# A decoder layer on eight cores: other places for four pieces of work around TensorE's waits

**Trace summary.** One profiled execution on the slowest core, in us unless ns is written; L12 is line 12 of the kernel. 1 busy time (PEld: TensorE's weight loads), 2 busy tenths in 40 slices (PEclk: granted clock), 3 DMA queues, 4 the chain that ended last, 5 costly groups with the idle time before them and its releaser, 6 DMA issues.

```text
span 298.1 us, 4849 instructions; the slowest of 8 cores (294.9 to 298.1 us)
## 1 busy us (share of the span) xinstructions
PE 277.7 (93%) x1790; PEld 202.7 (68%) x1790; DVE 234.4 (79%) x452; ACT 168.9 (57%) x285; POOL 30.8 (10%) x37
## 2 busy tenths in 40 slices
PE   0579999999999999999999999988999999999995
PEld 0469985778745886355665665654999997788832
DVE  3465789997699999997998889997477889766354
ACT  3567996984295154786894987851464435321011
POOL 2001667051004040000000000000000000000000
PEclk9999999999999999999999999999999999999999
DMA  6999979994048950999999999999989999999941
GB/s 150 304 324 320 258 285 342 296 345 167 4 160 318 306 200 29 356 319 328 332 345 334 352 351 345 351 340 346 329 301 336 321 334 340 345 344 343 349 157 35
DMA packets 13350, 85.26 MB, mean 286 GB/s; under 512 B 1548, under 2 KB 1804, under 8 KB 3984
## 3 DMA queue, kind: packets, MB, share of 16 engines
q1 hardware_dynamic: 12840, 83.83, 83.9%
q0 software_dynamic: 272, 1.05, 1.2%
q10 hardware_dynamic: 216, 0.09, 0.1%
HBM read 84.70 MB, written 0.26 MB: 285 GB/s over the span
## 4 chain that ended last, share of the span: by engine, by line
PE 65%; DVE 21%; DMA 4%; ACT 4%; issue 3%; SPq 1%; DVEq 0%; ACTq 0%
DVE wlo L1082 12%; PE bank L1224 12%; PE bank L1226 12%; PE bank L1225 12%; PE bank L1271 7%; PE bank L1572 6%; PE bank L1264 5%; DMA raw<-panel 4%; ACT whi L877 2%; PE bank L1243 2%; PE bank L1293 2%; PE bank L1297 2%; PE bank L1298 2%; PE bank L1496 1%; DVE prob L1069 1%
## 5 line engine op out<-in xcount | busy, mean ns | idle before, releaser
L1082 DVE TENSOR_TENSOR wlo<-raw,whi 128x1024 fp32r<-128x1024 f32 (+1 forms) x96 | 110.8, 1200 | 13.9 <-ACT whi L877 12.9
L877 ACT ACTIVATE whi<-raw 128x1024 fp32r<-128x1024 f32 (+1 forms) x96 | 94.4, 1035 | 4.9 <-PE bank L1226 3.1
L1271 PE MATMUL bank<-x_t,raw 128*128 128x66 f32 x352 | 55.1, 251 | 1.8 <-DVE xo_lo L1009 1.5
L1271 PEld LDWEIGHTS bank<-x_t,raw 128*128 128x128 f32 x352 | 51.9, 190 | 2.7 <-issue 2.5
L1224 PE MATMUL bank<-whi,xn_hi 128*128 128x256 f32 (+1 forms) x96 | 31.6, 329 | 13.2 <-DVE wlo L1073 11.1
L1224 PE MATMUL bank<-whi,xo_hi 128*68 128x512 f32 (+2 forms) x96 | 35.1, 369 | 0.0
L1226 PE MATMUL bank<-wlo,xo_hi 128*68 128x512 f32 (+2 forms) x96 | 33.9, 357 | 0.0
L1225 PE MATMUL bank<-whi,xo_lo 128*68 128x512 f32 (+2 forms) x96 | 33.9, 357 | 0.0
L1225 PE MATMUL bank<-whi,xn_lo 128*128 128x256 f32 (+1 forms) x96 | 31.1, 324 | 0.0
L1226 PE MATMUL bank<-wlo,xn_hi 128*128 128x256 f32 (+1 forms) x96 | 31.1, 324 | 0.0
L1224 PEld LDWEIGHTS bank<-whi,xn_hi 128*128 128x128 f32 x96 | 18.6, 194 | 15.1 <-issue 10.0
(11 more groups left out here) (208 smaller groups left out, 480.1 us busy)
## 6 DMA issues: line engine op xcount, KB each, us to landing
raw<-panel SPq DMA_DIRECT2D x71, 1024.0 KB, 10.4
raw<-panel SPq DMA_DIRECT2D x4, 512.0 KB, 11.7
x_tok<-x SPq DMA_DIRECT2D x4, 512.0 KB, 17.5
raw<-panel SPq DMA_DIRECT2D x2, 592.0 KB, 22.1
x_feat<-x_features SPq DMA_DIRECT2D x1, 1024.0 KB, 15.4
mem_feat<-mem_features SPq DMA_DIRECT2D x1, 1024.0 KB, 9.1
mem_tok<-mem POOLq DMA_DIRECT2D x1, 1024.0 KB, 14.4
x_feat<-x_features SPq DMA_DIRECT2D x2, 256.0 KB, 5.5
```

What stands on the lines that cost most here:

```text
L877: act.activation(whi[split_at[p] % N_SPLIT][:, sl], raw[place[p]][:, sl], ACT.Copy)\
L1082: dve.tensor_tensor(wlo[at][:, sl], raw[place[p]][:, sl], whi[at][:, sl], ALU.subtract)\
L1271: return pe.matmul(ps[:, c * UPR:(c + 1) * UPR], w[:, k, c * P:(c + 1) * P], x2_t[:, k, :], start=start, stop=stop)
```

**Timings so far.**

| | before |
|---|---|
| time, median of 3 runs | 299.89 us (299.77 to 300.75) |
| the profiled execution's own time | 299.93 us |
| its span on the slowest core (5) | 298.1 us (all cores 294.9 to 298.1) |
| PE busy | 277.7 us (93%) |
| DVE busy | 234.4 us (79%) |
| ACT busy | 168.9 us (57%) |
| chain that ended last | PE 65%, DVE 21%, DMA 4%, ACT 4% |
| HBM read | 84.70 MB |

**Reference program.**

```python
xn = rmsnorm(x, g_mix)
proj = xn @ w_in          # b, c, h, q, k, v, qi, ki, wi, qm, gate logits
y_a = (b_a * causal_dwconv(c_a * h_a, conv_a_w)) @ w_a_out
q, k = rmsnorm(q), rmsnorm(k)                       # per head
y_b = dsa_attention(q, k, v, qi, ki, wi) @ w_b_out  # top 128 keys per row
km, vm = split(rmsnorm(mem, g_mem) @ w_mem_kv)
y_m = memory_attention(rmsnorm(qm), rmsnorm(km), vm) @ w_m_out
merged = sigmoid(g0) * y_a + sigmoid(g1) * y_b + sigmoid(g2) * y_m
x = x + merged @ w_o
gate, val = split(causal_dwconv(rmsnorm(x, g_ffn) @ w_up, conv_f_w))
return x + (silu(gate) * val) @ w_down
```

**Change tried.**

- The second key panel is loaded in two halves and split in quarters, as the first one was.
- b's turn, with the product and the low part that follow it, comes behind the seventh product after b's second one, where it came behind the fifth.
- The low part that stood ahead of the second wy product comes behind the merge sum of the second wm product, ahead of the low part that was there already. So two low parts of w_o panels follow each other there.
- The low part of the first value panel (up, 1), whose two pieces stood behind the third w_o product, has its first piece there and its second one behind x2's first turn. That turn comes after one k step of the last w_o product, where it came after two.

```diff
@@ -108,8 +108,8 @@
 
     indexer = [("idx", h) for h in range(IH)]
     rounds = [("topk", r) for r in range(TOPK // 8)]
-    add(("consts",), ("features", 0), ("split first", 0), ("split first", 1), ("features", 1))
-    add(*(("split first", q) for q in range(2, 4)), ("features", 2), ("split", 1), ("split low", 1),
+    add(("consts",), ("features", 0), ("split first", 0, 0), ("split first", 0, 1), ("features", 1))
+    add(*(("split first", 0, q) for q in range(2, 4)), ("features", 2), *(("split first", 1, q) for q in range(4)),
         ("features", 3))
     for p, (kind, i) in enumerate(panels):
         if kind == "k":
@@ -132,22 +132,26 @@
             add(("split", N_SPLIT), ("split low", N_SPLIT))
             continue
         if (kind, i) == ("wo", 3):
-            add(("turn", ("x2", 0)))
+            add(("turn", ("x2", 0)), ("split low", p + N_SPLIT - 2, 1))
         if (kind, i) == ("up", 1):
             add(("turn", ("x2", 1)))
         if (kind, i) == ("qi", 0):
             add(("gate scale",))
-        late = low_last if (kind, i) == ("up", 1) else []
+        late = low_last if (kind, i) in (("up", 1), ("wm", 1)) else []
         low_last = []
-        add(*late)
+        if kind == "up":
+            add(*late)
+            late = []
         if p + N_SPLIT - 1 < len(panels) and not whole(panels[p + N_SPLIT - 1]):
             add(("split", p + N_SPLIT - 1))
             low_last = [("split low", p + N_SPLIT - 1)]
+            if (kind, i) == ("wo", 2):
+                low_last = [("split low", p + N_SPLIT - 1, 0)]
             if (kind, i) == ("up", 0):
                 low_last = [steps.pop()] + low_last
             elif (kind, i) == ("q", 0):
                 behind_turns, low_last = [steps.pop()] + low_last, []
-            elif (kind, i) not in (("wm", 0), ("wm", 1), ("wo", 0), ("wo", 1), ("wo", 2)):
+            elif (kind, i) not in (("wm", 0), ("wy", 1), ("wm", 1), ("wo", 0), ("wo", 1)):
                 add(*low_last)
                 low_last = []
         if kind in ("v", "km", "vm"):
@@ -186,7 +190,7 @@
                 later(1, ("turn", ("u",)))
                 later(6, ("short conv",))
             if (kind, i) == ("b", 1):
-                later(5, ("turn", ("b",)), ("short conv low",))
+                later(7, ("turn", ("b",)), ("short conv low",))
         elif kind[0] == "g":
             product("product", (kind, i // 2), i % 2)
             if kind == "gy" and i < 2:
@@ -195,7 +199,9 @@
             product("product", (kind, i), 0)
             if kind == "wm":
                 later(1, ("turn", ("mg", i)))
-            add(*low_last)
+                add(*late)
+            if (kind, i) != ("wy", 1):
+                add(*low_last)
         elif kind == "wo":
             product("product", ("wo", i % 2), i // 2)
             add(*low_last)
@@ -447,10 +453,10 @@
         feat_landed = [sem(f"features{i}_landed") for i in range(5)]
         mem_feat_landed, mem_tok_landed = sem("memory_features_landed"), sem("memory_tokens_landed")
         columns_landed, pos_landed = sem("constant_columns_landed"), sem("row_positions_landed")
-        first_landed = sem("first_half_panel_landed")
+        first_landed = [sem(f"key_panel{i}_first_half_landed") for i in range(2)]
         raw_landed = [sem(f"raw{i}_landed") for i in range(N_RAW + 6)]
         stored = sem("stored")
-        first_hi, first_lo = sem("first_panel_hi"), sem("first_panel_lo")
+        first_hi, first_lo = sem("key_panel_hi"), sem("key_panel_lo")
         hi_done, panel_used = sem("weight_hi_done"), sem("panel_used")
         lo_done = {"dve": sem("weight_lo_done_dve"), "pool": sem("weight_lo_done_pool")}
         bank_ready = sem("bank_ready")
@@ -614,12 +620,13 @@
 
             half = KD // 2
             load_features(0, slice(0, half * P))
-            first = raw[0][:, :].rearrange("p (k n) -> p k n", k=KD)
-            sp.dma_start(first[:, 0:half, :], source[0][:, 0:half, :]).then_inc(first_landed, 16)
+            first, second = [raw[i][:, :].rearrange("p (k n) -> p k n", k=KD) for i in range(2)]
+            sp.dma_start(first[:, 0:half, :], source[0][:, 0:half, :]).then_inc(first_landed[0], 16)
             load_features(1, slice(half * P, KD * P))
             sp.dma_start(first[:, half:KD, :], source[0][:, half:KD, :]).then_inc(raw_landed[0], 16)
             load_features(2, slice(KD * P, KD * 2 * P))
-            load_panel(1)
+            sp.dma_start(second[:, 0:half, :], source[1][:, 0:half, :]).then_inc(first_landed[1], 16)
+            sp.dma_start(second[:, half:KD, :], source[1][:, half:KD, :]).then_inc(raw_landed[1], 16)
             load_features(3, slice(KD * 2 * P, KD * T))
             for i in range(3):
                 load_tokens(i)
@@ -862,9 +869,9 @@
                     act.activation(silu[:, j % 2, :], conv[:, j % 2, 0:2 * OWN], ACT.Silu).then_inc(silu_done, 1)
                 elif kind == "split first":
 
-                    q = step[1]
-                    act.wait_ge(first_landed if q < 2 else raw_landed[0], 16)
-                    act.activation(whi[0][:, quarter(q)], raw[0][:, quarter(q)], ACT.Copy)\
+                    p, q = step[1:]
+                    act.wait_ge(first_landed[p] if q < 2 else raw_landed[p], 16)
+                    act.activation(whi[p][:, quarter(q)], raw[p][:, quarter(q)], ACT.Copy)\
                        .then_inc(hi_done if q % 2 else first_hi, 1)
                 elif kind == "split":
 
@@ -1068,13 +1075,13 @@
                         at = prob[:, u % N_PROB, i * w:(i + 1) * w]
                         dve.tensor_scalar(at, at, st[:, 4 + i:5 + i], None, ALU.mult).then_inc(prob_done, 1)
                 elif kind == "split first":
-                    q = step[1]
-                    dve.wait_ge(hi_done if q % 2 else first_hi, q // 2 + 1)
-                    dve.tensor_tensor(wlo[0][:, quarter(q)], raw[0][:, quarter(q)], whi[0][:, quarter(q)], ALU.subtract)\
+                    p, q = step[1:]
+                    dve.wait_ge(hi_done if q % 2 else first_hi, 2 * p + q // 2 + 1)
+                    dve.tensor_tensor(wlo[p][:, quarter(q)], raw[p][:, quarter(q)], whi[p][:, quarter(q)], ALU.subtract)\
                        .then_inc(lo_done["dve"] if q % 2 else first_lo, 1)
                 elif kind == "split low":
                     p = step[1]
-                    for piece in range(2):
+                    for piece in step[2:] or range(2):
                         if piece_engine[2 * p + piece] == "dve":
                             sl = piece_slice(p, piece)
                             at = split_at[p] % N_SPLIT
@@ -1338,9 +1345,9 @@
                     p = panel_at[kind, half]
                     w = split_panel(p)
                     for k in range(KD):
-                        if (p, t) == (0, 0) and k % 4 == 0:
-                            pe.wait_ge(first_lo, k // 4 + 1)
-                        elif k % 4 == 0 or (p, t, k % 4) == (0, 0, 2):
+                        if t == 0 and k % 4 == 0:
+                            pe.wait_ge(first_lo, 2 * p + k // 4 + 1)
+                        elif k % 4 == 0 or (t, k % 4) == (0, 2):
                             wait_piece(pe, p, k // 4)
                         if half == 0:
                             pe.wait_ge(feat_lo, KD * min(t, 2) + k + 1)
@@ -1396,9 +1403,9 @@
                     p = panel_at["wo", 2 * part + key[1]]
                     if (key[1], part) == (1, 1):
 
-                        own_rows(ps, slice(0, 512), m, p, start=False, stop=False, ks=range(2))
+                        own_rows(ps, slice(0, 512), m, p, start=False, stop=False, ks=range(1))
                         do_turn(("x2", 0))
-                        last = own_rows(ps, slice(0, 512), m, p, start=False, ks=range(2, 4))
+                        last = own_rows(ps, slice(0, 512), m, p, start=False, ks=range(1, 4))
                     else:
                         last = own_rows(ps, slice(0, 512), m, p, start=part == 0, stop=part == 1)
                     bank_done, panel_end = part == 1, True
```

**Outcome.** New time over old: 0.9935, so faster.

| | before | after |
|---|---|---|
| time, median | 299.89 us | 298.13 us (5 runs, 297.19 to 298.54) |
| ratio, 95% interval | 1 | 0.9935 (0.9911 to 0.9958) |
| profiled execution: time, span | 299.93, 298.1 us (core 5) | 297.91, 296.1 us (core 7) |

The change makes the kernel 1.8 us faster by the medians and 1.9 us by the ratio (0.65% of 299.89). Predicted were 3.0 us.

A forecast was written before the change was run, and what follows sets the result against it. TensorE was taken to bound the kernel except for a few waits on VectorE. The gains 0.5 + 1.2 + 0.15 + 1.1 = 2.95 us gave 296.9 us, range 295.7 to 298.6.

The forecast's parts named there:

- the second key panel: Before that panel's first product: the 2.1 us wait goes locally, of which 0.5 us were counted as gain.
- b's turn: Before the memory average: VectorE reaches yb_lo about 1.35 us sooner, so the wait of 1.2 us goes.
- the merge: Before the merged turn: the 0.9 us wait goes, but the third w_o product waits instead; 0.15 us kept.
- x2's turn: Before the first up products: half of 2.35 us moves behind the turn, so 1.1 of 1.5 us go.

**Why the prediction was right, though its sum was too large.**

The prediction was 296.9 us, 3.0 us faster, with a range of 295.7 to 298.6 us; 298.13 lies in it. The forecast of 3.0 us itself lies outside what the ratio allows (1.3 to 2.7 us): the width of the range covered it. It summed four terms: 0.5 us at the second key panel, 1.2 at b's turn, 0.15 at the merge, 1.1 at x2's turn. Main cause of the measured gain: on VectorE, work that nobody waited for no longer stands ahead of three tensors that TensorE waits for, and that is worth 1.02 us from the first indexer score to the merge and 1.03 us from there to the up products, on every core within 0.15 us.

**b's turn: right.** It was said that DVE reaches yb_lo, the tensor that TensorE waits for before the memory average, without the turn's product, an idle of 0.55 us and ya_lo's 0.44, about 1.35 us sooner, and that the wait of 1.2 us goes. In the trace yb_lo directly follows the low parts and begins 1.35 us sooner, counted from the first indexer score; the wait has gone, and the stretch it lies in is 1.02 us shorter (129.12 to 128.10). No run takes b's turn back alone. But the stretch took 128.1 to 128.2 us with any one of the other three parts undone, and 129.2 with the second panel's part alone, which leaves b's turn as its cause. The rest of the 1.2 is not settled.

**The merge: its mechanism was right, but it was added up as if it stood alone.** The step was that the 0.9 us before the second merged turn go and nearly all come back before the third w_o product, since four low pieces now stand ahead of mT_lo; 0.15 us were left. The wait of 0.9 us is gone and one of 0.6 us for mT_lo is there. With x2's part taken out, the merge part gave 0.21 us (20.07 to 19.86), close to the term. But beside x2's part it costs 0.2 us: the kernel without it took 18.84 us for the stretch, with it 19.04. With the low parts moved behind the merge sum, and the first low piece of the value panel behind them, DVE comes late to x2's sum, and the wait before x2's turn grows from 0.18 to 0.57 us. Alone the merge part and x2's part are worth 0.21 + 1.23 = 1.44 us, together 1.03.

**x2's turn: its size was right alone, too large beside the merge part.** Forecast were 1.1 us of the 1.5. Alone the part is worth 1.23 us, beside the merge part 0.82. The step that failed is the reading of the order: the first low piece was taken to run behind x2's sum, on the near side of the turn, as the description of the change has it too. The list puts a low part ahead of the product step unless the product is named in an exception, and the change takes the third w_o product off that exception. So DVE does this piece before the sum. Put behind the sum, the wait of 0.57 us fell to 0.17 and the stretch to 18.73 us, and x2's part is then worth 1.13 us beside the merge part (19.86 to 18.73), the size of the forecast. The turn also stands one k step sooner, so that PE waited for 0.57 us with one more k step to do; no run puts the turn back alone, so what that costs is not shown.

**The second key panel: the step that failed most.** It was forecast that 2.1 us of wait go, of which 0.5 us reach the end. With this part undone the ratio stayed as it was (0.9936 against 0.9935, each uncertain by 0.7 us); alone, it gave 1.0018 (0.9988 to 1.0047), which just excludes 0.5 us. The traces show three things that bear on it.
- The wait was large on one core only. Before the change it was 2.1 us on core 5, 1.0 and 0.5 on cores 6 and 4, and nil on the other five. The page of the profile shows the slowest core, and its lateness at the first score goes with its loads: x's fourth features landed at 21.5 us, where the median was 19.1, and the first score came at 59.6 us, where the median was 57.3.
- The start of the scores hangs little on that wait. From DVE's first low part of x's fourth features to the first score the quickest cores of all eight traces took 36.97 to 37.00 us, with and without this part. The three cores with 1.9 to 2.1 us of wait before the second panel's first product took 37.2, 37.5 and 37.9, and cores without it up to 39.1. So such a wait costs at most 0.2 to 0.9 us there; the forecast of 0.5 is possible for a core that has it.
- Two loads land later. The panel's first half came at 15.3 to 16.3 us, when the whole panel in one load came at 15.5 to 16.6, and x's fourth features about 1.0 us later than with one load. The Trainium skill, page "DMA: Bandwidth & Descriptors", section "Queues, rings and completion order", says that each DMA engine takes up the descriptors of a ring in their order. The landings agree: after the change x's fourth features landed behind the panel's second half on all eight cores, by 2.5 to 3.9 us. Why the half came no sooner than the whole had is open; the features' load was also issued about 1 us later. And the quarters with a single load were no faster (0.9949), so that this delay costs time is not shown.

The stretches of the trace give 1.02 + 1.03 + 0.07 = 2.1 us, and nothing at the start; that is a little above the 1.8 us of the medians and inside the interval of the ratio (1.3 to 2.7 us). The difference is not resolved; the start's scatter of 3 us between cores is larger than it.

**What to carry to other kernels.**

Before a wait at the start is priced, look for it on every core: here the slowest core showed 2.1 us that five of the eight did not have, and taking them away gave nothing that was measurable. When two parts of a change move work on the same engine within one stretch, don't add their gains: work pushed behind one deadline stands ahead of the next, and here it turned a gain of 0.2 us into a loss of 0.2 in the order as it stands. And where a list of steps sets the order on every engine, print the list itself before and after the change: here a low part came out ahead of the sum that it was read to follow.

**What the runs showed of the hardware.**

TensorE began at 8.4 to 11.7 us in the eight traces, but its matmuls reached their full pace at very different times: at 13.9 to 15.3 us on the cores of the kernel before, at 14.0 to 19.7 us after. Windows of 2 us of core 7 after the change, which ended last (window, length, then busy time and number of instructions of PE, PEld, DVE, ACT and POOL, granted clock, DMA share, GB/s):

```profile
14.00:16.00 2.00, 1.73 (x8) 1.73 (x9) 0.97 (x3) 0.60 (x3) 0.00 (x0) 1.00 0.96 358
16.00:18.00 2.00, 2.00 (x12) 2.00 (x12) 2.00 (x8) 2.00 (x8) 0.00 (x0) 1.00 0.97 387
18.00:20.00 2.00, 2.00 (x19) 2.00 (x18) 1.83 (x4) 1.95 (x4) 0.00 (x0) 1.00 1.05 412
```

And core 5 before the change:

```profile
14.00:16.00 2.00, 1.99 (x16) 1.99 (x17) 1.67 (x5) 1.54 (x6) 0.00 (x0) 1.00 1.05 315
16.00:18.00 2.00, 2.00 (x19) 2.00 (x18) 1.30 (x5) 0.91 (x4) 0.00 (x0) 1.00 0.92 289
```

A 256-column matmul follows the last one after 0.213 us (256 columns at 1.2 GHz) until 17.9 us on core 7 after, and after 0.119 us from then on, close to the 0.107 us of 2.4 GHz; on core 5 before the quick pace was there from 14.2 us. PE had worked since 9.9 us in the one and 10.0 in the other, with one break each (1.5 and 1.1 us). The column of the granted clock reads 1.00 throughout, as the trace of core 7 holds no record of the clock before 17.9 us, so the level has to be read from the durations. The 16 slow matmuls from 14.27 us on cost core 7 about 16 x 0.094 = 1.5 us, which is most of the 1.8 us by which PE's busy time is larger there than on core 5 before. The Trainium skill, page "TensorE: Matmul & The Clock Gate", section "Part 1: The HAM clock gate", says that the number of matmuls at the low clock differs from run to run of the same kernel; the eight cores of one trace agree, as the time at which the pace rose differs by up to 5.7 us with the same instructions. Core 2 after the change, whose pace rose last, at 19.7 us, took 38.99 us from x's fourth features to the first score, 2.0 us over the quickest, without any wait before the second panel's product. But the other traces do not bear out that a late rise alone costs so much: a core of the kernel with the first low piece behind x2's sum had its rise at 17.7 us and took 36.97 us, and core 3 before the change had it at 14.5 us and took 38.21. What sets these differences between cores is open.
